# Zero products on TensorE around the phase boundaries of a two-layer decoder kernel, and one projection moved

## The chip, the cores and the metric

One NeuronCore of a Trainium2 chip runs the whole kernel. The metric is the device time of one execution in microseconds (us), the median of several runs; lower is better.

## The reference, cut to what matters

256 tokens of width 1024 pass through two layers. Layer 0 is gated linear attention (GLA), layer 1 a softmax attention with a forget gate (FoX), and each is followed by PEER: every token picks 128 single-neuron experts out of 16,384 by product keys, and takes their rows of two tables.

```python
h = x + gla_mixer(rmsnorm(x), ...)            # q, k, v, r, low-rank decay
h = h + peer_ffn(rmsnorm(h), ...)             # layer 0
k_sh, v_sh, c_sh = shared_kv(h, ...)
h = h + fox_mixer(rmsnorm(h), w_q, w_o, k_sh, v_sh, c_sh)
h = h + peer_ffn(rmsnorm(h), ...)             # layer 1
# peer_ffn, one chunk of 128 tokens:
u = take(u_tab, ids); a = gelu(einsum('cd,chkd->chk', x, u))
v = take(v_tab, ids); out = einsum('chk,chkd->cd', gates * a, v)
```

## The kernel before, in words

The tokens are two tiles of 128, one token to a partition. The kernel goes through four PEER phases, numbered 0 to 3: (layer 0, tile 0), (layer 0, tile 1), (layer 1, tile 0), (layer 1, tile 1). A phase handles 128 slots (experts of every token), in 16 rounds of 8 slots, and a round in two halves of 4 slots, so that a phase has 32 halves, 0 to 31. For each slot GpSimd (POOL) issues an indirect DMA that gathers 128 rows of 4 KB of the u table (L539) and one of the v table (L553) into rings of 8 places. VectorE (DVE) multiplies each u row with the token and sums it (L838). After four slots ScalarE (ACT) applies gelu (L1219), multiplies with the gates (L1224) and, for the slots that TensorE takes, builds a diagonal matrix of the weights (L1232). TensorE (PE) then multiplies that diagonal with the v row into the PSUM pair `acc` (L1648). The slots 2 and 3 of each round go to VectorE instead (L848). So PE has two slots in an even half and four in an odd one; each slot leaves four matmul records, 8 in an even half and 16 in an odd one. A v place is given back by `v_free` at the end of its slot's products, and POOL's next gather into it waits for that.

Everything else (attention, projections, routing) is put between these halves, by a list of calls written out by hand for each engine. Each engine executes its own list in order. In the list of PE, `experts(ph, first, last)` stands for the products of some halves, and it is a loop where there are four or more. `experts_begin` clears `acc` with two products of zeros (L1638) after VectorE has taken the sums of the phase before. `experts_end` closes the sums with two products of zeros (L1658) and raises `acc_full`. VectorE waits for `acc_full` and adds `acc` to `h` (L874), which ScalarE's mean square and then the next phase's norm need; VectorE has the first dot products of the next phase behind it by then, and this add stands ahead of the second half's.

At the beginning of phases 1 and 2 PE has halves 0 and 1, the transposes of the normed rows (L1471), and half 2; ScalarE copies the transposed rows (L1149) before its part of half 2. Behind half 2 come a 16-column product (L1488) and the K, V and Q projections with the halves between them.

SyncE (SP) loads weights in one fixed order, 1 MB blocks into a few places; a load waits until the product that used the place before is done. Tile 1's q projection (`queries_gla(1, "q1")`, L1764) has two such blocks, and is one piece ahead of half 5 of phase 0. Its result is taken by ScalarE after half 5 (`take_q(1)`), and first needed by VectorE in `level_apply(1, 0)`, after half 9. The blocks of the fourth quarter of the queries (`queries(0, 0, 3)`) come behind them in SP's order.

At the very start PE executes 12 products of zeros (L1665, `WARM`), and waits for the first normed rows from VectorE (L606). It transposes them (L1471), ScalarE copies them (L1142), and a 16-column product for the decay (L1488, `low_rank`) follows, then a small one (L1683), then q and k.

PSUM has four pairs of banks; `pair_uses` writes down which product uses which pair in which order.

Of the kernel before, what the change touches and what calls it, by code (L numbers as in the profile page):

```python
# [12 lines left out]

P = 128
D = 1024
WARM = 12
KC = D // P
HALF = 512
TILES = 2
# [11 lines left out]
SUB = 4  # L31
ROUNDS = SLOTS // RING
VEC_SLOTS = [2, 3]
PE_SLOTS = [j for j in range(RING) if j not in VEC_SLOTS]
VEC = len(VEC_SLOTS)
QUARTER = ROUNDS // 4
# [128 lines left out]
def pair_uses():  # L165


    out = []

    def turn(*keys, among=(0, 1, 2)):  # L170
        for key in keys:
            last = next((p for _, p in reversed(out) if p in among), among[-1])
            out.append((key, among[(among.index(last) + 1) % len(among)]))

    turn(("T", "mix0", 0), ("glr", 0), ("z", 0), ("q", 0), ("k", 0), ("T", "mix0", 1))
    for i in range(LEVELS):
        if i % 4 == 0:
            out.append((("v" if i == 0 else "r", 0), 0))
        turn(("level", 0, i), among=(1, 2))
    turn(("o", 0))  # L180
    out += [(("glr", 1), 2), (("v", 1), 3), (("z", 1), 2)]
    turn(("keys", 0, 0), ("keys", 0, 1), among=(0, 1))
    turn(("T", "o0", 0), ("wo", 0, 0), ("T", "ffn0", 0), ("route", 0, 0, 0), among=(0, 1))
    out.append((("r", 1), 2))

    turn(("route", 0, 0, 1), ("k", 1), ("route", 0, 0, 2), ("q", 1), among=(0, 1))
    turn("kdec", "state", *[("level", 1, i) for i in range(LEVELS)], among=(0, 1))
    turn(("o", 1), ("route", 0, 0, 3), ("T", "o0", 1), ("wo", 0, 1), ("T", "ffn0", 1), ("route", 0, 1, 0), ("route", 0, 1, 1),
         among=(0, 1))
    for b in range(TILES):  # L190
        before = (0, 1) if b == 0 else (1, 0)
        out += [(("T", "kv", b), 1), (("fl", b), 0), (("K", b), 1),
                (("route", *before, 2), 0), (("V", b), 1), (("route", *before, 3), 0), (("Q", b), 1)]
        if b == 0:
            out += [(("keys", 1, 0), 0), (("keys", 1, 1), 0)]
        out += [(("att", b, 0), 0), (("att", b, 1), 1), (("T", "o1", b), 0), (("wo", 1, b), 1),
                (("gain", "ffn1", b), 0), (("T", "ffn1", b), 1), (("route", 1, b, 0), 0),
                (("route", 1, b, 1), 1)]
    turn(*[("route", 1, 1, j) for j in range(2, 4)], ("gain", "final", 0), ("gain", "final", 1), among=(0, 1))
    return out  # L200
# [25 lines left out]
def yoco_kernel(nc, a, out):  # L226
# [9 lines left out]
    with ExitStack() as ctx:  # L236
# [97 lines left out]
        def flat(t):  # L334
            return t[:, :, :].rearrange("p a b -> p (a b)")
# [73 lines left out]
        def multiplied(key):  # L409

            return w_used, RELEASE_OF[key] + 1
# [167 lines left out]
        def _(dve):  # L579
# [50 lines left out]
            def level_apply(b, i):  # L630

                m = P >> (i + 1)
                e = scratch[:, (i % 2) * HALF:(i % 2 + 1) * HALF].rearrange("p (n c) -> p n c", c=2 * m)
                x = scratch[:, D + (i % 2) * HALF:D + (i % 2 + 1) * HALF].rearrange("p (n c) -> p n c", c=2 * m)
                kk = qkT[:, b, 1, :, :].rearrange("p h (n c) -> p (h n) c", c=2 * m)
                qq = qkT[:, b, 0, :, :].rearrange("p h (n c) -> p (h n) c", c=2 * m)
                dve.wait_ge(fade_ready, fades(b, i))
                if i >= 2:
                    dve.wait_ge(*full(("level", b, i - 2)))
                nc.vector.tensor_tensor(x[:, :, 0:m], kk[:, :, 0:m], e[:, :, 0:m], ALU.mult)  # L640
                nc.vector.tensor_tensor(x[:, :, m:2 * m], qq[:, :, m:2 * m], e[:, :, m:2 * m], ALU.mult
                                        ).then_inc(faded_ready, 1)
# [10 lines left out]
            def fades(b, i):  # L653

                return b * (LEVELS - 1) + i + 1
# [457 lines left out]
        def _(act):  # L1113
# [121 lines left out]
            def experts(ph, first, last):  # L1235
                quarter = (last - 1) * 4 // HALVES
                act.wait_ge(routed, ph * 4 + quarter + 1)
                in_halves(act, half, ph, first, last)
# [89 lines left out]
            take_k(1)  # L1328
            experts(0, 3, 5)
            take_query(0, 0, 2)  # L1330
            experts(0, 5, 6)
            act.wait_ge(*multiplied(("q1", 1)))
            take_q(1)
            experts(0, 6, 7)
            gate_exp(0, 0, 2)
            act.wait_ge(*full("kdec"))
            frees("kdec", nc.scalar.activation(kdec[:, :, :].rearrange("p h k -> p (h k)"),
# [4 lines left out]
                                                flat(pair_of("state")), ACT.Copy))  # L1342
            for i in range(LEVELS - 1):
                experts(0, 8 + i, 9 + i)
                fade(1, i)
            experts(0, 15, 16)
            nc.scalar.activation(faded_end,
# [96 lines left out]
        def _(pe):  # L1444
# [30 lines left out]
            def clear(bank):  # L1475

                nc.tensor.matmul(bank, zeros16[:, 0:P], zeros16[:, :], start=True, stop=False)
# [159 lines left out]
                for i in range(2):  # L1637
                    nc.tensor.matmul(acc[:, i, :], zeros16[:, 0:P], zeros16[:, :], start=True, stop=False)  # L1638

            def half(ph, r, q):  # L1640

                for k, j in enumerate(PE_SLOTS):
                    if j // SUB != q or is_last(r, j):
                        continue
                    pe.wait_ge(v_loaded[j], r * 16 + 16)
                    pe.wait_ge(diag_ready, r * len(PE_SLOTS) + (k + 1))
                    for i in range(2):
                        ins = nc.tensor.matmul(acc[:, i, :], diag[:, k, :], v_ring[:, j, i * HALF:(i + 1) * HALF],  # L1648
                                               start=False, stop=False)
                    ins.then_inc(v_free, 1)  # L1650

            def experts(ph, first, last):
                in_halves(pe, half, ph, first, last)

            def experts_end(ph):

# [4 lines left out]
            pe.sem_inc(v_free, len(PE_SLOTS))  # L1661

            pe.wait_ge(zeros_ready, 1)
            for i in range(WARM):
                nc.tensor.matmul(acc[:, i % 2, :], zeros16[:, 0:P], zeros16[:, :], start=True, stop=True)  # L1665
            pe.wait_ge(consts, 3)
            transpose_rows(("mix0", 0), rows)
            pe.wait_ge(*freed(("T", "mix0", 0)))
# [15 lines left out]
                                           glrT[:, b * P:(b + 1) * P], start=True, stop=True)  # L1684
                fills(("z", b), ins)

            def queries_gla(b, weights):
                pair = take(("q", b))
                dst = flat(pair)
                clear(pair[:, 0, :])  # L1690
                for i in range(2):
                    last_product_T(weights, i, x_of(("mix0", b)), lambda m, mm: dst[0:mm, m * P:(m + 1) * P], HALF)

            low_rank(0)
            decays(0)
            queries_gla(0, "q")
            pair = take(("k", 0))
            dst = flat(pair)
            clear(pair[:, 0, :])
# [61 lines left out]
            queries(0, 0, 2)  # L1761
            experts(0, 4, 5)
            scores(0, 0, 2)
            queries_gla(1, "q1")  # L1764
            experts(0, 5, 6)

            pe.wait_ge(z_ready, 2)
# [10 lines left out]
                c = slice(g * GDV, (g + 1) * GDV)  # L1778
                ins = nc.tensor.matmul(dst[:, c], kdec[:, g, :], vtok[:, 0, c], start=True, stop=True)
            fills("state", ins)  # L1780
            experts(0, 7, 9)
            for i in range(LEVELS):
                experts(0, 9 + i, 10 + i)
                level(1, i)
# [21 lines left out]
            queries(0, 1, 1)  # L1806
            experts(0, 27, 28)
            scores(0, 1, 1)
            experts(0, 28, HALVES)
            experts_end(0)  # L1810

            for ph, b in ((1, 0), (2, 1)):
                before = PHASES[ph]
                experts_begin(ph)
                experts(ph, 0, 2)
                transpose_rows(("kv", b), rows)
                experts(ph, 2, 3)
                pe.wait_ge(kvT_ready, b + 1)
# [63 lines left out]
                queries(1, b, 1)  # L1882
                experts(ph, 27, 28)
                scores(1, b, 1)
                experts(ph, 28, HALVES)
                experts_end(ph)

            experts_begin(3)
# [35 lines left out]
```

## Time and profile before

| what | value |
|---|---|
| median of 3 runs | 1652.01 us (1648.18 to 1653.13) |
| the profiled execution, its own time | 1647.44 us |
| its span, first to last instruction | 1645.7 us |
| PE busy | 1257.7 us, 76% |
| VectorE busy | 1113.6 us, 68% |
| ScalarE busy | 514.8 us, 31% |
| GpSimd busy | 1009.2 us, 61% |
| moved by DMA | 623.57 MB, mean 379 GB/s |
| mean granted TensorE clock | 0.882 of full |

A row of a timeline gives the start in us, the duration in us, the engine and line, the operation, output and inputs, how many instructions are merged, and in brackets the idle time of the engine before it with what ended it. PEclk in a windows row is the granted TensorE clock as a share of 2.4 GHz: 1.00 is 2.4 GHz and 0.50 is 1.2 GHz. Matmul durations are modelled, and the last record of a piece reaches a little past the start of what follows, so the distance between starts is the safer price of a product.

### The profile page before, as it was taken

The numbers are of one execution on the slowest core, as the hardware profiler recorded it, in microseconds if no ns is written. First come the engines' busy times: TensorE is split into PE (matmuls) and PEld (weight loads), VectorE is DVE, ScalarE is ACT, GpSimd is POOL, SyncE is SP. The second block draws the span as 40 slices with busy tenths as digits, with TensorE's granted clock in tenths as the row PEclk, the third lists the DMA queues.
The fourth block names the chain that finished last, engine by engine and source line by source line (L and its number), as shares of the span: only waits on it lengthen the run. The fifth ranks groups of instructions, "written<-read, shape, count | busy, mean of one in ns | idle before, by whom it ended". The sixth has DMA issues, their size and how long they took to land.

```text
span 1645.7 us, 15625 instructions
## 1 busy us (share of the span) xinstructions
PE 1257.7 (76%) x4534; PEld 703.5 (43%) x4560; DVE 1113.6 (68%) x2405; ACT 514.8 (31%) x1398; POOL 1009.2 (61%) x1061
## 2 busy tenths in 40 slices
PE   8988877677855897786896598988888676766664
PEld 6555533343532555543362274744445244322221
DVE  3338777757678756756469758764658879855556
ACT  4222235422223312344213431245322222322222
POOL 3007757765667563675666755566567766777774
PEclk9999998888987898988998799998899888788877
DMA  9349999999999899999999999999899999999997
GB/s 375 83 145 345 416 418 419 418 413 340 415 418 420 308 363 377 417 419 361 390 415 419 418 358 418 419 419 362 300 418 417 419 381 372 388 418 418 419 420 294
DMA packets 186333, 623.57 MB, mean 379 GB/s; under 512 B 25600, under 2 KB 25600, under 8 KB 186256
## 3 DMA queue, kind: packets, MB, share of 16 engines
q0 software_dynamic: 147456, 536.94, 82.1%
q1 hardware_dynamic: 38800, 85.71, 13.7%
q8 instruction: 35, 0.57, 0.1%
q14 instruction: 42, 0.34, 0.1%
HBM read 621.53 MB, written 1.05 MB: 378 GB/s over the span
## 4 chain that ended last, share of the span: by engine, by line
PE 42%; DVE 22%; DMA 18%; issue 7%; ACT 5%; POOL 5%; DVEq 0%; SPq 0%; ACTq 0%
PE acc L1648 22%; DMA u_ring<-in_peer_u,ids 13%; DVE u_ring L838 11%; PE pair L1501 6%; DVE h L848 6%; PE pair L1573 5%; PE pair L1488 5%; POOL v_ring L553 4%; DMA wbuf<-in_peer_w_q 2%; ACT L1219 2%; DMA wbuf<-in_fox_w_o 1%; ACT weights_s L1224 1%; POOL u_ring L539 1%; ACT diag L1232 1%; DVE scratch L702 1%
## 5 line engine op out<-in xcount | busy, mean ns | idle before, releaser
L1648 PE MATMUL acc<-v_ring,diag 128*128 128x512 f32 x1524 | 781.4, 670 | 312.9 <-ACT diag L1232 309.5
L838 DVE SCALAR_TENSOR_TENSOR u_ring<-u_ring,pair 128x1024 f32<-128x1024 f32 x508 | 601.2, 1217 | 219.6 <-DMA u_ring<-in_peer_u,ids 214.9
L553 POOL DMA_INDIRECT v_ring<-in_peer_v,ids x512 | 495.9, 969 | 346.8 <-PE acc L1648 237.6
L539 POOL DMA_INDIRECT u_ring<-in_peer_u,ids x512 | 500.3, 977 | 270.2 <-issue 233.9
L1648 PEld LDWEIGHTS acc<-v_ring,diag 128*128 128x128 f32 x1524 | 320.6, 217 | 721.1 <-issue 582.2
L1219 ACT ACTIVATE gelus<-dots 128x4 f32<-128x4 f32 x128 | 26.5, 207 | 585.5 <-DVE u_ring L838 585.1
L848 DVE SCALAR_TENSOR_TENSOR h<-v_ring,weights_s,h 128x1024 f32<-128x1024 f32 x128 | 164.2, 1283 | 18.0 <-ACT weights_s L1224 11.3
L1232 ACT ACTIVATE diag<-ident,weights_s 128x128 f32<-128x128 f32 x381 | 125.3, 391 | 7.0
L1219 ACT ACT_TABLE_LOAD x56 | 71.8, 1283 | 161.7 <-DVE u_ring L838 161.2
L1573 PE MATMUL pair<-xT,wbuf 128*128 128x128 f32 x896 | 107.9, 283 | 15.1 <-DMA wbuf<-in_peer_w_q 13.2
L1573 PEld LDWEIGHTS pair<-xT,wbuf 128*128 128x128 f32 x896 | 106.9, 199 | 18.7 <-DMA wbuf<-in_peer_w_q 14.7
L1224 ACT ACTIVATE weights_s<-gelus,gates 128x1 f32<-128x1 f32 x512 | 109.1, 283 | 8.7 <-ACT gelus L1219 3.3
L1501 PE MATMUL pair<-wbuf,xT 128*128 128x512 f32 x184 | 82.5, 596 | 7.8 <-DMA wbuf<-in_kv_w 4.5
L698 DVE MAX8 top<-pair 128x8 f32<-128x128 f32 x64 | 15.0, 286 | 61.6 <-PE pair L1590 61.6
L1501 PEld LDWEIGHTS pair<-wbuf,xT 128*128 128x128 f32 x184 | 34.3, 190 | 52.4 <-issue 39.7
L838 DVE DVE_READ_ACCUMULATOR u_ring<-u_ring,pair 128x1 f32 x508 | 41.7, 82 | 0.0
L802 DVE TENSOR_REDUCE neg_max<-pair 128x2 f32<-128x256 f32 (+1 forms) x16 | 8.9, 555 | 46.4 <-PE pair L1603 46.4
L647 DVE COPY_PREDICATED late<-masks,pair 128x512 f32<-128x512 uint8 x16 | 11.6, 724 | 37.5 <-PE pair L1530 37.5
L1488 PE MATMUL pair<-gain,wbuf 128*128 128x128 f32 x256 | 31.4, 285 | 5.4 <-DMA wbuf<-in_fox_w_q 5.4
L1174 ACT ACTIVATE queryT<-pair 128x512 f32<-128x512 f32 x16 | 9.5, 592 | 83.0 <-PE pair L1573 83.0
L1488 PEld LDWEIGHTS pair<-gain,wbuf 128*128 128x128 f32 x256 | 31.0, 201 | 8.3 <-DMA wbuf<-in_fox_w_q 7.0
L691 DVE TENSOR_TENSOR h<-h,pair 128x1024 f32<-128x1024 f32 x4 | 4.9, 1220 | 40.7 <-PE pair L1501 40.7
(199 smaller groups left out, 1058.9 us busy)
## 6 DMA issues: line engine op xcount, KB each, us to landing
wbuf<-in_peer_w_q SPq DMA_DIRECT2D x24, 1024.0 KB, 12.2
wbuf<-in_kv_w SPq DMA_DIRECT2D x10, 1024.0 KB, 9.8
u_ring<-in_peer_u,ids POOLq DMA_INDIRECT x512, 8.7
v_ring<-in_peer_v,ids POOLq DMA_INDIRECT x512, 8.5
wbuf<-in_fox_w_q SPq DMA_DIRECT2D x8, 1024.0 KB, 9.8
wbuf<-in_fox_w_o SPq DMA_DIRECT2D x8, 1024.0 KB, 10.3
wbuf<-in_gla_w_o SPq DMA_DIRECT2D x7, 1024.0 KB, 8.3
wbuf<-in_gla_w_in SPq DMA_DIRECT2D x6, 1024.0 KB, 10.3
```

Of the source, the lines that this page charges most:

```text
L539: pool.indirect_dma_start(u_ring[:, j, :], None, u_rows, bass.IndirectOffsetOnAxis(ap=ids[:, b, at:at + 1], axis=0)).then_inc(u_loaded[j], 16)
L553: pool.indirect_dma_start(v_ring[:, j, :], None, v_rows, bass.IndirectOffsetOnAxis(ap=ids[:, b, at:at + 1], axis=0)).then_inc(v_loaded[j], 16)
L702: ins = nc.vector.match_replace(work[:, g, :], vals[:, g, 0:8], src[:, g, :], LOW)
L838: nc.vector.scalar_tensor_tensor(out=u_ring[:, j, :], in0=u_ring[:, j, :], scalar=1.0, in1=near, op0=ALU.mult, op1=ALU.mult, accum_out=dot ...
L848: nc.vector.scalar_tensor_tensor(out=h[:, b, :], in0=v_ring[:, jv, :], scalar=weights_s[:, jv:jv + 1], in1=h[:, b, :], op0=ALU.mult, op1=A ...
L1219: nc.scalar.activation(gelus[:, s], dots[:, s], ACT.Gelu).then_inc(dots_free, 1)
L1224: ins = nc.scalar.activation(weights_s[:, j:j + 1], gelus[:, j:j + 1], ACT.Copy, scale=gates[:, b, bass.ds(r * RING + (j - ph * SLOTS), 1)])
L1232: nc.scalar.activation(diag[:, k, :], ident[:, :], ACT.Copy, scale=weights_s[:, j:j + 1]).then_inc(diag_ready, 1)
L1488: ins = nc.tensor.matmul(dst(m // P, mm), w[:, k, m:m + mm], x[:, c], start=(n < P and c == 0), stop=last)
L1501: ins = nc.tensor.matmul(dst[:, o, :], x[:, c, :], w[:, k, o * HALF:(o + 1) * HALF], start=(c == 0), stop=(c == KC - 1))
L1573: ins = nc.tensor.matmul(dst[:, 0, m * P:(m + 1) * P], w[:, k, m * P:(m + 1) * P], x[:, c, :], start=False, stop=(c == KC - 1 and m == 3))
L1648: ins = nc.tensor.matmul(acc[:, i, :], diag[:, k, :], v_ring[:, j, i * HALF:(i + 1) * HALF], start=False, stop=False)
```

## The change

Three things are changed. First, PE executes products of zeros at more places: 20 instead of 12 at the start; in halves 28 to 31 of phases 0, 1 and 2, and in halves 0 and 1 of phases 1 and 2, nine behind each of the two slots of an even half and four behind each of the four slots of an odd one, added into `acc`; and 20 into a free PSUM pair between `experts_end` of phases 0 and 1 and the next `experts_begin`. A product of zeros is 128 columns of bf16 zeros against 512, as in the first 12. Second, tile 1's q is multiplied in two parts, the first ahead of half 7 and the second ahead of half 8 of phase 0, behind the product called "state"; ScalarE takes it after half 8, and VectorE waits for that in `level_apply(1, 0)`. Third, the order of the uses of the PSUM pairs follows. `SOME` is defined and not used.

```diff
-WARM = 12
+WARM = 20
...
+FULL, SOME = (9, 4), (5, 2)
...
-    turn(("route", 0, 0, 1), ("k", 1), ("route", 0, 0, 2), ("q", 1), among=(0, 1))
-    turn("kdec", "state", *[("level", 1, i) for i in range(LEVELS)], among=(0, 1))
+    turn(("route", 0, 0, 1), ("k", 1), ("route", 0, 0, 2), among=(0, 1))
+    turn("kdec", "state", ("q", 1), *[("level", 1, i) for i in range(LEVELS)], among=(0, 1))
...
+                if i == 0:
+                    dve.wait_ge(*freed(("q", b)))
...
-            experts(0, 5, 6)
-            act.wait_ge(*multiplied(("q1", 1)))
-            take_q(1)
-            experts(0, 6, 7)
+            experts(0, 5, 7)
...
             for i in range(LEVELS - 1):
                 experts(0, 8 + i, 9 + i)
+                if i == 0:
+                    act.wait_ge(*multiplied(("q1", 1)))
+                    take_q(1)
                 fade(1, i)
...
+            def warm(dst, n, start=False):
+                for i in range(n):
+                    nc.tensor.matmul(dst[:, i % 2, :], zeros16[:, 0:P], zeros16[:, :], start=start, stop=start)
+
-            def half(ph, r, q):
+            def half(ph, r, q, more=(0, 0)):
...
                     ins.then_inc(v_free, 1)
+                    warm(acc, more[q])
-            def experts(ph, first, last):
-                in_halves(pe, half, ph, first, last)
+            def experts(ph, first, last, more=(0, 0)):
+                in_halves(pe, lambda ph, r, q: half(ph, r, q, more), ph, first, last)
...
-            queries_gla(1, "q1")
             experts(0, 5, 6)
...
             fills("state", ins)
-            experts(0, 7, 9)
+            queries_gla(1, "q1", [0])
+            experts(0, 7, 8)
+            queries_gla(1, "q1", [1])
+            experts(0, 8, 9)
...
-            experts(0, 28, HALVES)
+            experts(0, 28, HALVES, FULL)
             experts_end(0)
             for ph, b in ((1, 0), (2, 1)):
                 before = PHASES[ph]
+                pe.wait_ge(*freed(("route", *before, 0)))
+                warm(pair_of(("route", *before, 0)), 20, True)
                 experts_begin(ph)
-                experts(ph, 0, 2)
+                experts(ph, 0, 2, FULL)
...
-                experts(ph, 28, HALVES)
+                experts(ph, 28, HALVES, FULL)
                 experts_end(ph)
```

## Rows read from the trace of the kernel before

**Rows 1.** The chain that ended last, shares of the span by engine and line.

```profile
PE 42%; DVE 22%; DMA 18%; issue 7%; ACT 5%; POOL 5%; DVEq 0%; SPq 0%; ACTq 0%
...
PE acc L1648 22%; DMA u_ring<-in_peer_u,ids 13%; DVE u_ring L838 11%; PE pair L1501 6%; DVE h L848 6%; PE pair L1573 5%; PE pair L1488 5%; POOL v_ring L553 4%; DMA wbuf<-in_peer_w_q 2%; ACT L1219 2%; DMA wbuf<-in_fox_w_o 1%; ACT weights_s L
```

**Rows 2.** Windows: span, then busy of PE, PEld, DVE, ACT, POOL; PEclk, DMA share, GB/s.

```profile
150.00:370.00 220.00, 163.75 (x605) 95.09 (x608) 160.48 (x363) 78.44 (x200) 151.70 (x158) 0.88 1.03 417
...
390.00:540.00 150.00, 103.03 (x325) 53.21 (x327) 112.47 (x251) 40.81 (x117) 97.10 (x100) 0.86 1.03 418
...
540.00:600.00 60.00, 53.66 (x285) 36.98 (x286) 30.24 (x60) 20.26 (x63) 34.56 (x36) 0.94 0.87 304
```

**Rows 3.** Timeline of PE at the start.

```profile
1.37 4.91 PE L1665 MATMUL acc<-zeros 128*128 128x512 bf16 x12 [1.37 <-POOL zeros L497]
...
9.14 1.94 PE L1471 MATMUL pair<-ident,rows 128*128 128x128 f32 x8 [2.87 <-DVE rows L606]
...
12.19 3.59 PE L1488 MATMUL pair<-xT,narrow 128*16 128x128 f32 x16 [1.11 <-ACT xT L1142]
```

**Rows 4.** Windows of all engines, the start.

```profile
9.20:15.90 6.70, 5.47 (x24) 3.70 (x24) 0.00 (x0) 1.10 (x2) 5.51 (x11) 0.50 1.05 404
```

**Rows 5.** Timeline of PE, later pieces at the full clock.

```profile
520.34 0.61 PE L1638 MATMUL acc<-zeros 128*128 128x512 bf16 x2 [1.39 <-DVE h L874]
...
520.78 3.60 PE L1648 MATMUL acc<-v_ring,diag 128*128 128x512 f32 x8
...
542.86 1.04 PE L1471 MATMUL pair<-ident,rows 128*128 128x128 f32 x8
...
556.09 1.92 PE L1488 MATMUL pair<-xT,narrow 128*16 128x128 f32 x16
```

**Rows 6.** The chain in order of time: sixteen products at the full clock.

```profile
565.69 6.87 PE acc L1648 x16
```

**Rows 7.** Timeline of PE around tile 1's q.

```profile
200.57 5.33 PE L1488 MATMUL pair<-xn,wbuf 128*128 128x128 f32 x32 [3.66 <-DMA wbuf<-in_gla_w_in]
...
227.20 8.80 PE L1648 MATMUL acc<-v_ring,diag 128*128 128x512 f32 x16 [2.65 <-ACT diag L1232]
```

**Rows 8.** Timeline of SP in phase 0.

```profile
205.92 6.56 SPq L465 DMA_DIRECT2D wbuf<-in_peer_w_q  x2
```

**Rows 9.** Timeline of PE, end of phase 0.

```profile
471.17 3.70 PE L1648 MATMUL acc<-v_ring,diag 128*128 128x512 f32 x8 [2.80 <-ACT diag L1232]
...
487.22 8.71 PE L1648 MATMUL acc<-v_ring,diag 128*128 128x512 f32 x16 [12.35 <-ACT diag L1232]
...
496.27 3.70 PE L1648 MATMUL acc<-v_ring,diag 128*128 128x512 f32 x8 [0.34 <-ACT diag L1232]
...
508.51 10.01 PE L1648 MATMUL acc<-v_ring,diag 128*128 128x512 f32 x16 [8.54 <-ACT diag L1232]
```

**Rows 10.** Timeline of PE, end of phase 1.

```profile
887.42 13.42 PE L1648 MATMUL acc<-v_ring,diag 128*128 128x512 f32 x24 [8.63 <-ACT diag L1232]
...
906.17 9.15 PE L1648 MATMUL acc<-v_ring,diag 128*128 128x512 f32 x16 [5.33 <-ACT diag L1232]
```

**Rows 11.** Timeline of PE, end of phase 2.

```profile
1282.88 11.97 PE L1648 MATMUL acc<-v_ring,diag 128*128 128x512 f32 x24 [8.77 <-ACT diag L1232]
...
1300.96 9.73 PE L1648 MATMUL acc<-v_ring,diag 128*128 128x512 f32 x16 [6.11 <-ACT diag L1232]
```

**Rows 12.** Timeline of DVE, end of phase 0.

```profile
519.06 1.22 DVE L874 TENSOR_TENSOR h<-h,acc 128x1024 f32<-128x1024 f32 x1 [3.51 <-PE acc L1658]
```

**Rows 13.** Timeline of PE, beginning of phase 1.

```profile
533.66 9.37 PE L1648 MATMUL acc<-v_ring,diag 128*128 128x512 f32 x16 [9.29 <-ACT diag L1232]
...
549.73 6.43 PE L1648 MATMUL acc<-v_ring,diag 128*128 128x512 f32 x8 [5.82 <-ACT diag L1232]
```

**Rows 14.** Timeline of PE, beginning of phase 2.

```profile
930.47 8.94 PE L1648 MATMUL acc<-v_ring,diag 128*128 128x512 f32 x16 [9.29 <-ACT diag L1232]
...
946.10 6.22 PE L1648 MATMUL acc<-v_ring,diag 128*128 128x512 f32 x8 [5.82 <-ACT diag L1232]
```

More of the change, by code:

```diff
@@ L1663, in _ @@
             pe.wait_ge(zeros_ready, 1)
-            for i in range(WARM):
-                nc.tensor.matmul(acc[:, i % 2, :], zeros16[:, 0:P], zeros16[:, :], start=True, stop=True)
+            warm(acc, WARM, True)
             pe.wait_ge(consts, 3)
@@ L1685, in decays, with queries_gla @@
                 fills(("z", b), ins)
[L1687 to L1691, printed above, removed]
+            def queries_gla(b, weights, parts):
+                if 0 in parts:
+                    clear(take(("q", b))[:, 0, :])
+                dst = flat(pair_of(("q", b)))
+                for i in parts:
                     last_product_T(weights, i, x_of(("mix0", b)), lambda m, mm: dst[0:mm, m * P:(m + 1) * P], HALF)
@@ L1695, in _ @@
             decays(0)
-            queries_gla(0, "q")
+            queries_gla(0, "q", range(2))
             pair = take(("k", 0))
```

## The prediction

> **What bounds the kernel now.** I read the chain of waits first. PE has 42% of it, VectorE 22% and DMA 18%, and the products of the experts alone 22% [rows 1]. No single engine bounds it, so each stretch has to be looked at for itself, and the windows do that. From 150 to 370 us and from 390 to 540 us DMA moves 417 and 418 GB/s, and the transfers set the pace; from 540 to 600 us, the beginning of phase 1, it moves 304 while PE is busy for 53.66 of 60 us [rows 2]. There PE's own list is the bound, and DMA waits for the places that PE gives back. Then I read PE's timelines where zeros are added, with two questions: at which clock do the real products run, and does the engine wait for them or they for it? The zeros are there in order of the list, so where PE arrives late already, each of them is a delay.
>
> **The price of one product of zeros.** At the start the 12 take 4.91 us, most of them at half rate, about 0.43 us each [rows 3]. At 2.4 GHz two of them begin at 520.34 and the next product at 520.78, so 0.22 us each [rows 5]. An even half gets 18 of them, 3.96 us, an odd one 16, 3.52 us, at the full clock. The real work at the full clock is 6.87 us for the 16 records of an odd half [rows 6] and so 3.43 for 8. A filled odd half is 10.39 us long, a filled even one 7.39. Here the Trainium skill states the rule that speaks against the change (TensorE: Matmul & The Clock Gate, section on what each phase is for): matmuls stay in program order, and only weight loads are pulled ahead. The trace agrees in that the two zeros at 520.34 stand ahead of the half that begins at 520.78 [rows 5].
>
> **The start: -2.6 us.** The transposes begin at 9.14 after 2.87 us of idling and take 1.94 us, the 16 products behind them 3.59 [rows 3], and the clock is 0.50 from 9.2 to 15.9 us [rows 4]. The same work takes 1.04 and 1.92 us at the full clock [rows 5], so 0.90 and 1.67 us are to be had, 2.57 together. The eight more zeros begin where the twelve end, at 6.28, and take 8 x 0.22 = 1.8 us; they are over at 8.1, ahead of the transposes, and delay nothing. The chain goes on from there over q and k into a PE that is never idle, so the gain stays. The other bound is 0, if the clock falls in the 1.1 us ahead of the transposes or in those of ScalarE's copy. I take 2.6, since the gaps left are much shorter than 2.87.
>
> **Tile 1's q: 0.** PE today waits 3.66 us for the first block [rows 7] and again for the second, and half 5 stands behind. These waits are worth nothing by themselves: DMA moves 417 GB/s all over this stretch [rows 2], and its bytes stay the same. A full rate of 421 instead would give 220 x (1 - 417/421) = 2.1 us, and this is the bound on the gain. At the new place PE is idle for 2.65 us ahead of half 7 [rows 7]. A part is 16 products with two records each, and the first one takes 5.33 us with a wait in them [rows 7]; twice that, 10.7 us, is the bound on the loss, if DMA did not cover any of it. On SP nothing is added, but the two blocks of the fourth quarter of queries, issued from 205.92 today [rows 8], move some 25 us back; they lie idle until those queries, over 100 us later. On ScalarE the wait for q's product now stands ahead of the first decay exponential, `fade(1, 0)`, for which VectorE waits in `level_apply(1, 0)`, as it now does for q's copy; that is a half later, about 10 us, so both have time. I take 0, the nearest row being the one of DMA.
>
> **The ends of phases 0, 1, 2: +5.8 us.** VectorE stands idle for 3.51 us ahead of the sum of phase 0 at 519.06, until PE's last half is through [rows 12]. So PE's last half is on the path. It takes 10.01, 9.15 and 9.73 us today, partly at the half clock [rows 9, 10, 11]. Filled and at the full clock it takes 10.39: later by 0.4, 1.2 and 0.7, or 2.3 in sum. Zeros buy the faster products and then cost more than they bought. To this comes a late arrival. In phase 0, half 29 begins at 487.22 and takes 8.71 + 3.52, so half 30 begins at 499.5, not 496.27, and ends at 506.8, still ahead of the 508.51 at which half 31's diagonals are ready [rows 9]: 0. In phase 1 halves 29 and 30 begin at 887.42 and take 13.42 in one piece; with 34 zeros, 7.48 us, they end at 908.3, against 906.17: +2.1 [rows 10]. In phase 2 the same from 1282.88 gives 11.97 + 7.48, so 1302.3 against 1300.96: +1.4 [rows 11]. Together 5.8. The low bound is 2.3, with no late arrival; the high one is 9.3, if one filled last half also begins at the half clock and loses what a filled half 1 would, 3.5 us.
>
> **The beginnings of phases 1 and 2: +4.7 us.** The 20 zeros take 4.4 us from `acc_full` on, and `acc` is free about 1.4 us after it, so half 0 is 3.0 us late and ends, filled, 12.2 us after `acc_full`. Half 1 begins 14.7 us after it (518.95 to 533.66 [rows 13]), because of VectorE and ScalarE, so half 0's lateness is covered, and PE is idle for 2.5 us. Half 1 takes 9.37 and 8.94 us today, beginning at the low clock after 9.29 us of idling [rows 13, 14]. If the clock holds it takes 10.39, +1.0 and +1.45; if not, 3.52 more than today. After 2.80 us of idling eight records took 3.70 us, at the full clock [rows 9]; after 2.65 us sixteen took 8.80, partly at the half clock [rows 7]. So it goes either way, and I take the middle, 2.35 each. The transposes stand behind half 1, then ScalarE's two copies, and then half 2, for which PE today idles 5.82 us and which then takes 6.43 and 6.22 us, not 3.43 [rows 13, 14]. There are no zeros in that gap, so the clock falls there as it does today, and what I would most like to gain, 3.0 and 2.8 us, is not touched. Bounds: 2.45 and 7.0.
>
> **The sum.** -2.6 + 0 + 5.8 + 4.7 = +7.9 us. The profiled execution took 1647.4 us and would take 1655.3; it lies 4.6 below the median of the runs, 1652.0, which is what is compared, and from there the sum gives 1659.9. With all costs at their low bounds it is 0.0 (-2.6 - 2.1 + 2.3 + 2.4), 1652; at the high ones +16.3 from the boundaries (9.3 + 7.0) and 0 from the start, or 1668, and up to 10.7 more if q were uncovered, which DMA's steady 417 makes unlikely. A measurement of this kernel can tell about 0.3%, 5 us, from no change.
>
> **Rivals.** *The clock is held through half 2, and the zeros lie in waits.* Then half 2 gives back 3.0 and 2.8 us, the start 2.6, and the filled halves cost nothing since VectorE and DMA set the time around them: -8.4, 1643.6 us. This is the other side. It needs PEclk at 1.00 ahead of half 2 of phases 1 and 2 (around 549 and 946 us), across a gap of 5.82 us, and this point decides. Against it speaks that after 5.33 and 6.11 us of idling sixteen records took 9.15 and 9.73 us [rows 10, 11]; for it, that the zeros before the gap are dense. The Trainium skill's table on why this matters (TensorE: Matmul & The Clock Gate) advises to leave no long gaps between bursts of matmuls, which is for this case; the change leaves this gap open, and the rows of today show the fall. 0.15.
>
> *The delays at the boundaries are absorbed.* The queue of DMA is deep (417 to 418 GB/s up to 540 us [rows 2]), and VectorE's idle 3.51 us could shrink by other work instead of growing. Then only the start is left, 1649.4 us, or a part of the delays beside it. For it speaks that gathers already issued go on; against it, that VectorE and PE themselves wait for each other here and DMA falls to 304 GB/s behind it. 0.33.
>
> *The zeros at the start don't hold the clock.* Then the change doesn't do there what it says, and all else stands: +10.5, 1662.5 us. It lies in the range of the forecast and is part of its 0.52.
>
> **How the numbers follow.** The forecast, PE later at every boundary, has 0.52, and 0.07 of it falls short of 5 us. Slower by over 0.3%: 0.45. Within: 0.30 from the absorbed delays, 0.07 from the forecast, 0.37 together. Faster: 0.15, and 0.03 from the absorbed case with a gain in DMA at the q: 0.18. The predicted time is the forecast's, 1660. Its own range is 1652 to 1668. The range for 8 in 10 reaches down to 1646, over the absorbed case and into part of the fast one, and up to 1667.
>
> **What would show it.** Right: transposes of 1.0 us at 9.1 us and PEclk 1.00 behind them; q's product in PE's gap ahead of half 7 with DMA at the same rate; the last half of phases 0 to 2 at 10 us or more with the zeros in it, and VectorE idle for 4 us or more ahead of its sum; half 1 of phases 1 and 2 at 10.4 us or over; half 2 still near 6 us. Wrong: a last half that ends earlier after its diagonals than today, PEclk 1.00 ahead of half 2, or a DMA rate from 540 to 600 us above 304 GB/s.

## The result, and the profile after

The changed kernel is slower: 1657.29 us median of 13 runs (1653.63 to 1660.09), against 1648.75 us for the kernel before in 13 runs of the same time (1646.35 to 1653.13). The ratio is 1.005, with a 95% interval of 1.0039 to 1.0061, so +8.5 us. The forecast was +7.9 us and 1660; the kernel before came out 3.3 us below the 1652.0 from which that was counted.

The profiled execution has a span of 1656.1 us, 10.4 more than before. Its page begins so:

```profile
span 1656.1 us, 16292 instructions
...
PE 1327.1 (80%) x4880; PEld 733.5 (44%) x4880; DVE 1114.1 (67%) x2405; ACT 514.8 (31%) x1398; POOL 1009.4 (61%) x1061
```

PE has 69 us more of work, about what the 320 added products of zeros take at 0.22 us, and the other engines have what they had. Now PE's timeline at the start:

```profile
1.38 6.93 PE L1647 MATMUL acc<-zeros 128*128 128x512 bf16 x20 [1.38 <-POOL zeros L499]
8.71 1.06 PE L1475 MATMUL pair<-ident,rows 128*128 128x128 f32 x8 [0.41 <-DVE rows L608]
10.89 1.92 PE L1492 MATMUL pair<-xT,narrow 128*16 128x128 f32 x16 [1.11 <-ACT xT L1146]
```

The transposes and the 16-column product run at the full clock, 1.06 and 1.92 us for 1.94 and 3.59 [rows 3], and q's product begins at 14.48 instead of 17.45 us. Next the end of phase 2, PE's timeline, from the first slot of half 29 to the zeros behind half 31:

```profile
1290.85 3.78 PE L1657 MATMUL acc<-v_ring,diag 128*128 128x512 f32 x4 [4.87 <-ACT diag L1236]
1294.43 1.91 PE L1647 MATMUL acc<-zeros 128*128 128x512 bf16 x4
...
1311.42 1.88 PE L1657 MATMUL acc<-v_ring,diag 128*128 128x512 f32 x4
1313.14 1.03 PE L1647 MATMUL acc<-zeros 128*128 128x512 bf16 x4
1314.00 1.88 PE L1657 MATMUL acc<-v_ring,diag 128*128 128x512 f32 x4
...
1321.74 0.59 PE L1668 MATMUL acc<-zeros 128*128 128x512 bf16 x2
```

From half 29's first product on PE never idles again until the end of the phase, 31 us later. The last half is 10.3 us long, from 1311.42 to 1321.74, against 9.73 [rows 11]; it has no wait in front of it, where before it had 6.11 us of idling. VectorE waits for it. Its sums of phases 0, 1 and 2, each from a timeline of VectorE:

```profile
516.70 1.22 DVE L878 TENSOR_TENSOR h<-h,acc 128x1024 f32<-128x1024 f32 x1 [4.07 <-PE acc L1668]
919.43 1.22 DVE L878 TENSOR_TENSOR h<-h,acc 128x1024 f32<-128x1024 f32 x1 [5.79 <-PE acc L1668]
1322.44 1.22 DVE L878 TENSOR_TENSOR h<-h,acc 128x1024 f32<-128x1024 f32 x1 [6.49 <-PE acc L1668]
```

The three waits were 3.51 [rows 12], 2.64 and 3.21 us before: 7.0 us more in sum. The beginning of phase 1, PE's timeline:

```profile
526.55 2.10 PE L1647 MATMUL acc<-zeros 128*128 128x512 bf16 x9
531.29 3.06 PE L1657 MATMUL acc<-v_ring,diag 128*128 128x512 f32 x4 [2.64 <-ACT diag L1236]
534.15 1.66 PE L1647 MATMUL acc<-zeros 128*128 128x512 bf16 x4
...
543.38 1.04 PE L1475 MATMUL pair<-ident,rows 128*128 128x128 f32 x8
550.24 6.48 PE L1657 MATMUL acc<-v_ring,diag 128*128 128x512 f32 x8 [5.83 <-ACT diag L1236]
```

Half 1 begins after 2.64 us of idling, its first four records take 3.06 us and not 1.7, and it lasts 12.1 us, to 543.38, against 9.37 [rows 13]. Half 2 behind it still idles 5.83 us and takes 6.48 us, as before. The windows of all engines over the long stretches:

```profile
150.00:370.00 220.00, 165.17 (x608) 94.86 (x606) 160.24 (x350) 76.18 (x192) 152.68 (x157) 0.86 1.02 415
390.00:540.00 150.00, 123.05 (x439) 62.08 (x438) 111.86 (x248) 40.32 (x115) 93.39 (x97) 0.93 1.03 414
540.00:600.00 60.00, 53.87 (x290) 37.08 (x289) 27.36 (x50) 20.26 (x63) 32.88 (x35) 0.94 0.84 290
```

From 390 to 540 us the granted clock went from 0.86 to 0.93 of full, and nothing came of it: DMA moved 418 GB/s there and now 414 [rows 2]. From 540 to 600 us it moves 290, not 304; counted over 60 us from the transposes of each kernel it is 294 for 306, and 353 for 376 in phase 2.

### The profile page after: what moved, and what is told of

Read it like the earlier page. It is cut to its first block, busy times and chain, and to the rows that moved or that the text cites. A ratio compares the mean times of both kernels' runs of the same rounds, so it can differ in the third digit from the quotient of the medians.

```text
span 1656.1 us, 16292 instructions
## 1 busy us (share of the span) xinstructions
PE 1327.1 (80%) x4880; PEld 733.5 (44%) x4880; DVE 1114.1 (67%) x2405; ACT 514.8 (31%) x1398; POOL 1009.4 (61%) x1061
## 3 DMA queue, kind: packets, MB, share of 16 engines
q1 hardware_dynamic: 38800, 85.71, 13.6%
## 4 chain that ended last, share of the span: by engine, by line
PE 42%; DVE 23%; DMA 18%; issue 7%; POOL 5%; ACT 5%; DVEq 0%; SPq 0%; ACTq 0%
PE acc L1657 21%; DMA u_ring<-in_peer_u,ids 13%; DVE u_ring L842 11%; PE pair L1505 6%; DVE h L852 6%; PE pair L1492 4%; POOL v_ring L555 4%; PE pair L1577 4%; DMA wbuf<-in_peer_w_q 2%; PE acc L1647 2%; POOL u_ring L541 2%; ACT L1223 1%; DMA wbuf<-in_fox_w_o 1%; ACT weights_s L1228 1%; ACT diag L1236 1%
## 5 line engine op out<-in xcount | busy, mean ns | idle before, releaser
L1577 PEld LDWEIGHTS pair<-xT,wbuf 128*128 128x128 f32 x896 | 105.6, 197 | 19.2 <-DMA wbuf<-in_peer_w_q 15.2
L1647 PE MATMUL acc<-zeros 128*128 128x512 bf16 x292 | 77.4, 405 | 1.4 <-POOL zeros L499 1.4
L1647 PEld LDWEIGHTS acc<-zeros 128*128 128x128 bf16 x292 | 30.2, 104 | 59.0 <-issue 37.6
L651 DVE COPY_PREDICATED late<-masks,pair 128x512 f32<-128x512 uint8 x16 | 11.6, 725 | 35.6 <-PE pair L1534 35.6
## 6 DMA issues: line engine op xcount, KB each, us to landing
wbuf<-in_gla_w_in SPq DMA_DIRECT2D x6, 1024.0 KB, 10.9
```

Of the source, the lines that this page charges most:

```text
L1577: ins = nc.tensor.matmul(dst[:, 0, m * P:(m + 1) * P], w[:, k, m * P:(m + 1) * P], x[:, c, :], start=False, stop=(c == KC - 1 and m == 3))
L1647: nc.tensor.matmul(dst[:, i % 2, :], zeros16[:, 0:P], zeros16[:, :], start=start, stop=start)
```

## Where the time went, stretch by stretch

The profile has marks that every version passes: PE's transposes of the normed rows and VectorE's sum at a phase's end. The table has the distance between their starts in us, each read from the timelines of one profiled execution. The versions to the right are the experiments below: the zeros at the ends alone, those at the beginnings alone, the ends without the last half, and all blocks in waits. Only the changed kernel and the last one have 20 zeros at the start.

```
stretch                                   before change ends begins not-last gaps
start to transposes, layer 0 tile 0        101.9   98.9 102.9 101.4  100.6   99.7
to transposes, layer 0 tile 1              322.1  322.2 321.6 322.2  324.7  324.3
to the sum of phase 0                       95.0   95.5  95.7  94.9   92.6   92.6
to the transposes behind half 1, phase 1    23.8   26.7  23.5  26.7   23.3   21.6
to the layer 1 transposes of phase 1       286.8  286.7 286.2 287.0  286.1  284.7
to the sum of phase 1                       86.2   89.3  89.6  86.5   86.1   84.2
to the transposes behind half 1, phase 2    23.4   26.7  23.6  26.7   23.6   21.5
to the layer 1 transposes of phase 2       286.2  286.4 285.8 285.9  285.9  286.1
to the sum of phase 2                       85.8   89.9  90.0  86.6   86.5   84.4
to the sum of phase 3                      327.1  326.2 326.4 326.5  326.5  324.2
```

In the changed kernel the start gives 3.0 us. The ends of the phases cost 0.5 + 3.1 + 4.1 = 7.7, the beginnings 2.9 + 3.3 = 6.2, and everything else, q's stretch with it, stays within 1 us: -3.0 + 7.7 + 6.2 = +10.9, of which the long stretches take back some 0.7; 10.4 was measured in this pair of executions, and 8.5 between the medians.

A column is one execution, and the kernel before scatters too. In the seven profiled executions in which the end of phase 0 is that of the kernel before, its stretch takes 92.9 to 95.0 us, and 95.0 is the one in the table; so the change costs 0.5 to 2.6 us there. The same stretch of phase 1 takes 86.1 to 86.5, that of phase 2 85.8 to 86.6. The kernel before of the table took 1647.44 us by its own time, and the medians that the experiments are compared with lie from 1647.78 to 1651.47, so a column and a ratio can differ by some 4 us.

## The experiments

The theory was the prediction's, called A in the expectations: a product of zeros costs where PE arrives late and gives where it lies in a wait. The rivals were B, that the moved q is what costs; C, that PE's lateness is absorbed by DMA; and D, that any product of zeros costs as such. A fifth, E, comes with its experiment. The diffs are cut to the lines that matter, what stands behind # is a remark, and the helper `warm` and the parameter `more` of `experts` come with each experiment that uses them.

**The start alone.**

```diff
-WARM = 12
+WARM = 20
```

> Only the start of the change: 20 products of zeros for 12. Theory A (a zero costs where PE arrives late, and gives where it lies in a wait): 2.6 to 3.0 us faster than before, transposes at about 8.7 us in about 1.05 us, and no later start of anything. Rival B (the zeros are harmless or useless, the moved q is what costs): 0.

Measured: 1646.27 us against 1647.78, ratio 0.9991 (0.9981 to 1.0002), not told apart from no change, though on the side expected. PE's timeline:

```profile
8.87 1.06 PE L1471 MATMUL pair<-ident,rows 128*128 128x128 f32 x8 [1.38 <-DVE rows L606]
11.05 3.17 PE L1488 MATMUL pair<-xT,narrow 128*16 128x128 f32 x16 [1.11 <-ACT xT L1142]
```

The transposes are fast and the 16-column product behind them is not. The granted clock is 1.00 through the gap, up to 11.5 us, and 0.50 from 11.6 on: it fell half a microsecond after the product had begun. So the gain at the start is 1.4 us in this execution (100.5 for 101.9) and 3.0 in the changed kernel's. The start scatters with 12 zeros as well. In the nine profiled executions with 12, the transposes take 1.94 us in five and 1.06 to 1.29 in four, the 16-column product takes 3.3 to 3.6 in all, and q's product begins at 17.3 us on average; in the five with 20 the transposes take 1.06 in all, the product 1.92 in three and 3.2 and 3.4 in two, and q's begins at 15.2. The zeros give about 2.1 us. The next stretch, bound by DMA, was 325.8 us here; over all versions it scatters from 321.4 to 325.8, and can hide such a gain in one execution.

**The moved q alone.** The changed kernel without any added zeros, with 12 at the start.

```diff
-            queries_gla(1, "q1")
             experts(0, 5, 6)
...
-            experts(0, 7, 9)
+            queries_gla(1, "q1", [0])
+            experts(0, 7, 8)
+            queries_gla(1, "q1", [1])
+            experts(0, 8, 9)
```

> Only tile 1's q in two parts ahead of halves 7 and 8 of phase 0, no added zeros. Theory A: within 1.5 us of before, because DMA moves about 417 GB/s over this stretch in any case. Rival B: 5 to 10 us slower, all or most of what the change costs.

Measured: 1648.0 against 1647.78 us, ratio 1.0 (0.9988 to 1.0011). Rival B falls. PE no longer stands still for the weights:

```profile
220.81 3.73 PE L1492 MATMUL pair<-xn,wbuf 128*128 128x128 f32 x32
226.60 7.11 PE L1657 MATMUL acc<-v_ring,diag 128*128 128x512 f32 x16 [2.06 <-ACT diag L1236]
233.54 3.73 PE L1492 MATMUL pair<-xn,wbuf 128*128 128x128 f32 x32
```

Each part takes 3.73 us with no wait in it, and DMA moves 417 GB/s from 150 to 370 us, as before [rows 2]. The 3.66 us and more that PE waited for weights were worth nothing.

**The zeros at the ends of phases alone**, and **those at the beginnings alone.**

```diff
-            experts(0, 28, HALVES)
+            experts(0, 28, HALVES, FULL)      # and in phases 1 and 2
```

> Only the zeros behind the slots of halves 28 to 31 of phases 0, 1 and 2. Theory A: 5.8 us slower than before (2.3 to 9.3), and the sum of a phase at VectorE 1 to 3 us later after the diagonals of the last half. Rival B: within 1.5 us.

```diff
+                pe.wait_ge(*freed(("route", *before, 0)))
+                warm(pair_of(("route", *before, 0)), 20, True)
                 experts_begin(ph)
-                experts(ph, 0, 2)
+                experts(ph, 0, 2, FULL)
```

> Only the 20 zeros behind the end of phases 0 and 1 and the zeros behind the slots of halves 0 and 1 of phases 1 and 2. Theory A: 4.7 us slower (2.4 to 7.0); half 1 takes 10.4 to 12.9 us, and half 2 still begins at the half clock. Rival B: within 1.5 us.

Measured: 1657.36 us, ratio 1.0056 (1.0037 to 1.0075), for the ends, and 1655.53 us, 1.0051 (1.0033 to 1.0069), for the beginnings, against 1647.78. In microseconds that is 6 to 12 and 5 to 11, so each of them alone costs about as much as the change as a whole. By the profiled executions they are 0.7 + 3.4 + 4.2 = 8.3 and 2.9 + 3.3 = 6.2, plus 0.8 at the last end in the second, which is within the scatter of that stretch. So the costs add up in the stretches: 8.3 + 6.2 - 3.0 is 11.5, for the 10.9 of the table. By the medians they don't: 9.6 for the ends, 7.7 for the beginnings and 1.5 off at the start make 15.8 us, and the whole change cost 8.5. Only with all three at the low ends of their intervals do they meet it (6.1 + 5.4 - 3.1 = 8.4), and why the parts look dearer than the whole stays open. As to rival C, neither lateness is absorbed.

**Only the 20 zeros behind the end of phases 0 and 1.**

```diff
+                pe.wait_ge(*freed(("route", *before, 0)))
+                warm(pair_of(("route", *before, 0)), 20, True)
                 experts_begin(ph)
```

> The kernel before with only the 20 zeros between the end of phases 0 and 1 and the next beginning. Theory A: half 0 begins 3 us later and ends before half 1 can begin, so within 1.5 us of before, and half 1 still begins at the half clock and takes 9 to 10 us. Rival: half 0's late release of its places starves the gathers, 2 us slower or more.

Measured: 1649.45 against 1649.27 us, ratio 0.9998 (0.9984 to 1.0013). They are covered, as forecast, and by themselves useless. PE's timeline:

```profile
517.53 4.48 PE L1644 MATMUL pair<-zeros 128*128 128x512 bf16 x20
...
522.28 3.60 PE L1654 MATMUL acc<-v_ring,diag 128*128 128x512 f32 x8
532.40 9.39 PE L1654 MATMUL acc<-v_ring,diag 128*128 128x512 f32 x16 [6.52 <-ACT diag L1233]
```

Half 0 ends at 525.7, and 6.52 us of idling still stand ahead of half 1, which takes its 9.4 us.

**The ends without the last half.**

```diff
-            experts(0, 28, HALVES)
+            experts(0, 28, HALVES - 1, FULL)  # and in phases 1 and 2
+            experts(0, HALVES - 1, HALVES)
```

> The kernel before, with the change's zeros behind the slots of halves 28, 29 and 30 of phases 0 to 2, and none in half 31. It splits the cost of the ends in two. Theory A1 (late arrival and the last half's own zeros both count, as in the sum): half 31 begins 0, 2.1 and 1.4 us late but at the full clock, takes 6.9 us, and the sum comes 3, 0 and 1 us sooner than today; the time is 0 to 5 us below before and 8 or more below the version with zeros in all four halves. Theory A2 (the late arrival is most of the cost): 2 us slower than before or more.

Measured: 1642.97 against 1649.27 us, ratio 0.997 (0.9952 to 0.9988): faster. The zeros of the last half of three phases make the difference between +0.56% and -0.30%. The end of phase 2 in PE's timeline:

```profile
1299.85 2.10 PE L1644 MATMUL acc<-zeros 128*128 128x512 bf16 x9
1301.79 7.03 PE L1654 MATMUL acc<-v_ring,diag 128*128 128x512 f32 x16
1308.65 0.59 PE L1665 MATMUL acc<-zeros 128*128 128x512 bf16 x2
```

Half 31 stands right behind half 30's zeros and takes 6.9 us. In the table the three end stretches are 3.1, 3.5 and 3.5 us shorter than with zeros in it, near the price of 16 zeros at the full clock, 3.5 us, each time. Against the kernel before they are -2.4, -0.1 and +0.7, for -3, 0 and -1 expected: what the full clock gives is used up by the late arrival in phases 1 and 2, and kept in phase 0, where there is none. Some of the -2.4 is the scatter of that stretch; from half 31's first record to VectorE's sum it is 7.7 us here and 9.3 to 10.6 in the seven executions without zeros there, so 1.6 to 2.9 us. Theory A1 holds against A2, which had at least 2 us slower. But the three stretches account for 1.8 us and the interval of the runs is 2.0 to 7.9, so not all of the gain is located.

**A block of zeros in a wait instead of zeros between the slots.** Three experiments, one for each wait: ahead of the last half of phases 0 to 2, ahead of half 1 of phases 1 to 3, and ahead of half 2 of phases 1 and 2.

```diff
-            experts(0, 28, HALVES)            # phase 1: 20, phase 2: 24 zeros
+            experts(0, 28, HALVES - 1)
+            warm(acc, 36)
+            experts(0, HALVES - 1, HALVES)
```

> The kernel before, with 36, 20 and 24 zeros in one block ahead of the last half of phases 0, 1 and 2, in PE's idle time there (8.5, 5.3 and 6.1 us today; 0.22 us each), and none behind slots. Theory A (a zero that lies in a wait is free and keeps the clock, one behind a slot delays): the last half takes 6.9 us, not 10.0, 9.2 and 9.7, the sum at VectorE comes that much sooner, and the time falls by up to 8.3 us, at least by 3. Rival C (PE's lateness at the boundaries is absorbed by DMA; what costs in the change is the work of PE's queue itself): within 1.5 us. Rival D (any product of zeros costs as such): slower by 2 us or more.

```diff
-                experts(ph, 0, 2)             # phase 3 alike
+                experts(ph, 0, 1)
+                warm(acc, 38)
+                experts(ph, 1, 2)
```

> The kernel before, with 38 zeros in one block ahead of half 1 of phases 1, 2 and 3, in the 9.3 us of idling there. Theory A: half 1 takes 6.9 us, not 9.4 and 8.9, the transposes come 2 to 2.5 us sooner, the time falls by 4 to 7 us. Rival C: within 1.5 us. Rival D: slower.

```diff
                 transpose_rows(("kv", b), rows)
+                warm(acc, 23)
                 experts(ph, 2, 3)
```

> The kernel before, with 23 zeros behind the transposes of phases 1 and 2, in the 5.8 us of idling ahead of half 2, the gap that the change leaves open. Theory A: half 2 takes 3.5 us, not 6.4 and 6.2, and the time falls by 5.8 us, at least by 3. Rival C: within 1.5 us. Rival D: slower.

Measured, against 1651.47 us: 1645.97, ratio 0.9966 (0.9944 to 0.9987), so 5.6 us; 1642.78, ratio 0.9945 (0.9927 to 0.9962), 9.1 us; and 1646.31, ratio 0.9971 (0.9957 to 0.9985), 4.8 us. All three are faster, each by more than the 1.5 us that C allowed, and rivals C and D fall with them: a product of zeros that lies in a wait has no price of its own. The second gave more than the 4 to 7 us forecast, but its interval begins at 6.3.

**All three, with 20 zeros at the start.**

> The three kinds of blocks in PE's idle time together, and 20 zeros for 12 at the start; q as before, none behind slots. Theory A: the gains add, 15 to 22 us faster than before, about 1627 to 1633 us. Rival C: within 3 us of before. Rival D: slower.

Measured: 1629.15 against 1651.47 us, ratio 0.9864 (0.9841 to 0.9887), 22 us faster. PE's timeline at the same place as above:

```profile
509.07 7.03 PE L1654 MATMUL acc<-v_ring,diag 128*128 128x512 f32 x16
515.93 0.59 PE L1665 MATMUL acc<-zeros 128*128 128x512 bf16 x2
...
521.79 8.37 PE L1644 MATMUL acc<-zeros 128*128 128x512 bf16 x38
531.29 7.11 PE L1654 MATMUL acc<-v_ring,diag 128*128 128x512 f32 x16 [1.14 <-ACT diag L1233]
538.24 1.04 PE L1472 MATMUL pair<-ident,rows 128*128 128x128 f32 x8
539.11 5.13 PE L1644 MATMUL acc<-zeros 128*128 128x512 bf16 x23
545.11 3.67 PE L1654 MATMUL acc<-v_ring,diag 128*128 128x512 f32 x8 [0.87 <-ACT diag L1233]
```

Here each block ends at most 1.1 us before the product behind it is released, and each product is at the full clock: the last half 6.9 us for 10.0, half 1 6.95 for 9.37, half 2 3.6 for 6.43 [rows 9, 13]. The windows of the same execution say what it is worth:

```profile
538.00:549.00 11.00, 10.13 (x43) 4.72 (x42) 9.39 (x19) 5.88 (x23) 7.77 (x8) 1.00 1.02 419
540.00:600.00 60.00, 58.82 (x308) 39.01 (x307) 35.16 (x71) 19.47 (x61) 37.42 (x41) 1.00 0.95 359
```

DMA moves 359 GB/s from 540 to 600 us, not 304. Over 60 us from the transposes it is 360 for 306, and 407 for 376 in phase 2. The reading, which no run separates, is that PE gives places back sooner and the transfers go on. The column of the table adds up to 15 us and not 22: the profiled execution is the slowest of its six, 3.4 us above their median, and the one of the kernel before is 4.0 below the median that this one is compared with.

**A gap for which nobody waits.** Rival E was that a higher clock is worth time wherever it is. Its test is the version with all three kinds of blocks, and 34 zeros more ahead of half 29 of phases 0 to 2.

```diff
-            experts(0, 28, HALVES - 1)
+            experts(0, 28, 29)
+            warm(acc, 34)
+            experts(0, 29, HALVES - 1)
```

> All blocks in idle time, 20 zeros at the start, and 34 more zeros ahead of half 29 of phases 0 to 2. Half 29 then takes 6.9 us for 8.8 to 10, but nobody waits for it: half 31's diagonals come when DMA and VectorE let them. Theory A: within 2 us of the version without these (about 1629 us). Rival E (a higher clock is worth time wherever it is): 4 us faster or more.

Measured: 1628.87 us, ratio 0.9874 (0.9853 to 0.9895) to the kernel before; without these zeros 1629.15 and 0.9864. Half 29 takes 7.11 us in all three phases, and the time is the same within the intervals. Yet the test is not a clean one. In phase 1 the faster half let the block of 20 zeros begin and end sooner, and left a wait of 2.75 us behind it. PE's timeline, first without the zeros ahead of half 29, then with them:

```profile
893.82 4.48 PE L1644 MATMUL acc<-zeros 128*128 128x512 bf16 x20
899.48 7.11 PE L1654 MATMUL acc<-v_ring,diag 128*128 128x512 f32 x16 [1.18 <-ACT diag L1233]
```

```profile
889.23 4.26 PE L1644 MATMUL acc<-zeros 128*128 128x512 bf16 x19
896.24 8.80 PE L1654 MATMUL acc<-v_ring,diag 128*128 128x512 f32 x16 [2.75 <-ACT diag L1233]
```

The last half lost 1.7 us by it, and its end stretch takes 86.4 us for 84.2. In phases 0 and 2, where the block still ended in time, the end stretches take 93.1 for 92.6 and 83.5 for 84.4. So the stretches show no gain near the 4 us of rival E. The runs by themselves don't exclude it: each interval is some 3.5 us to either side, and 1.7 us were lost in phase 1.

**The best version**: all blocks, the moved q, and 30 zeros ahead of the last half of phase 3.

```diff
-            experts(3, HALVES - 2, HALVES)
+            experts(3, HALVES - 2, HALVES - 1)
+            warm(acc, 30)
+            experts(3, HALVES - 1, HALVES)
```

> All blocks in idle time, 20 zeros at the start, tile 1's q moved as in the change, and 30 zeros ahead of the last half of phase 3, where PE idles for 7.4 us and VectorE waits for the last sum. Theory A: the last four records take 1.8 us, not 3.6, and the two closing zeros 0.4, not 0.8: 2 us faster than the version without the tail, about 1627 us; the moved q adds nothing.

Measured: 1626.49 against 1649.27 us, ratio 0.9863 (0.9843 to 0.9883): 22.8 us below the kernel before, and 31 below the changed one by the medians. The tail in PE's timeline, where the kernel before had the four records in 3.46 us behind 8.41 us of idling:

```profile
1609.57 6.42 PE L1647 MATMUL acc<-zeros 128*128 128x512 bf16 x29
1616.40 1.96 PE L1657 MATMUL acc<-v_ring,diag 128*128 128x512 f32 x4 [0.40 <-ACT diag L1236]
1618.19 0.59 PE L1668 MATMUL acc<-zeros 128*128 128x512 bf16 x2
```

The stretch of phase 3 is 322.2 us here and 324.2 without the tail's zeros. From the first of the last four records to VectorE's sum it is 3.4 for 4.75 us, so 1.3 of the 2 us expected are shown at the place. In the ratio to the kernel before, 0.9863 for 0.9864, the two are not told apart.

## Why the prediction was right

The mechanism was right, zeros in program order that come where PE is already late, and the total owes something to luck. In the profiled pair the boundaries cost 13.9 us and not 10.5, which with the start is +10.9 for the +7.9 of the sum; the long stretches and the difference between profiled executions and medians brought that back to 8.5. The prediction itself gave this outcome 0.52.

**The start, -2.6:** measured -3.0 in the changed kernel's execution, -1.4 with the start alone, and 2.1 between the means of all executions with 20 and with 12. The transposes were fast in all five executions with 20 zeros; the gap ahead of them was 0.4 to 1.5 us there and 2.2 to 3.2 with 12. The 16-column product behind ScalarE's copy, 1.11 us, was at the full clock in three of the five. The lower bound of 0 did not occur.

**Tile 1's q, 0:** shown by its own run, 1.0 (0.9988 to 1.0011), and by the stretch of 322.2 for 322.1 us.

**The ends, +5.8:** measured +7.7 in the stretches of the changed kernel, 8.3 with the ends alone. The step by step part is right in kind: the last half is filled and later, VectorE waits 7.0 us more, and phase 0 costs 0.5 for 0.4 in this pair (up to 2.6 by the scatter above), since half 30 is through before the diagonals. Phase 1 came at 3.1 for 3.3. Phase 2 was mis-sized, 4.1 for 2.1: there half 29 began at 1282.88 in the kernel before and had the full clock from 1285.9 on, 3.0 us later; in the changed one it began at 1290.85 and was at the half clock until 1296, over 5 us. The windows, first of the kernel before, then of the changed one:

```profile
1279.00:1285.60 6.60, 2.72 (x4) 1.18 (x5) 6.43 (x24) 3.72 (x10) 5.07 (x6) 0.50 1.03 422
1285.90:1294.80 8.90, 8.90 (x21) 3.61 (x19) 8.36 (x27) 1.75 (x7) 6.25 (x7) 1.00 1.03 420
```

```profile
1291.00:1296.00 5.00, 5.00 (x8) 1.92 (x9) 4.90 (x13) 1.96 (x4) 3.78 (x5) 0.50 1.03 419
1296.20:1300.00 3.80, 3.80 (x12) 1.80 (x11) 3.63 (x20) 1.75 (x7) 0.99 (x2) 0.95 1.03 420
```

The sum had added zeros to the old duration as if the clock's course would stay: halves 29 and 30 with their zeros took 20.6 us, from 1290.85 to 1311.42, and not 19.45. The duration was also that of a lucky execution. Halves 29 and 30 of phase 2 took 11.97 us there, but 13.2 to 13.6 in eight of the nine other versions that have no zeros in them; without blocks a wait of 4 us and more stood behind them, so it did not show in its time. Of the rest, 0.8 us lie ahead of half 29, which begins 57.5 us after the layer 1 transposes in the kernel before and 58.3 in the changed one; without any zeros at the ends this goes from 57.3 to 58.8, so it is scatter and no cost of the change.

**The beginnings, +4.7:** measured +6.2. The term that was mis-sized is the middle between a held and a fallen clock. In both phases the clock fell, though not in the 2.64 us of idling ahead of half 1: the granted clock was full all through them, and fell 0.7 us after half 1 had begun, at 531.29 and 934.04. Windows of the changed kernel:

```profile
529.00:532.00 3.00, 0.71 (x2) 0.49 (x3) 2.68 (x7) 2.92 (x10) 2.08 (x4) 1.00 1.05 382
532.00:535.00 3.00, 3.00 (x5) 0.79 (x4) 2.86 (x6) 0.03 (x1) 2.39 (x3) 0.50 0.96 359
```

So it was near the upper bound, 3.5 each, both times. A gap that ends at the full clock is not yet a gap that was bridged. That half 0's lateness of 3 us is covered is shown by the 20 zeros alone, and that half 2 stays at 6.4 us by the profile.

**Program order.** The same kind of zeros, 68 in each of three phases, cost 9 us behind the slots of the last four halves, and 20 to 36 in one block in front of the last half give 5.6. In the rows of phase 2's end the second slot of half 31 begins 2.58 us after the first, at 1314.00, and 0.86 us of that are the four zeros between them. This is what the Trainium skill's rule says, that matmuls stay in program order (TensorE: Matmul & The Clock Gate, section on what each phase is for). The trace agrees.

**The rival of the held clock** needed the full clock ahead of half 2, and the change, which leaves 5.83 us open there, did not bring it. The experiment that closes this gap gave 4.8 us of the 5.8 that this rival put on it, so the mechanism is real and the change misses it. **The rival of absorbed delays** fell at every boundary: the stretches of each end and beginning lengthen, and none of the long ones behind them shortens by more than 0.9 us.

## What to carry to other kernels

In this kernel the products of zeros that keep TensorE's clock up paid in one block inside a wait, sized to end just before the wait does, and ahead of work that another engine waits for. The size depends on what stands in front: with a faster half ahead of it, a block of 20 ended 2.75 us too soon and the half behind it lost 1.7 us. Behind each piece of real work they make every later piece late by their own length, and can use up more than the clock gives. Before filling a gap, read who waits for the product behind it: zeros ahead of half 29, the weights' wait of q, and a granted clock raised from 0.86 to 0.93 over 150 us showed no gain. And read a duration that a sum rests on in more than one execution: here the same two halves took 12.0 or 13.6 us.

## What the runs showed that was not expected

The gains of the separate blocks did not show in the same stretch in each execution. With zeros ahead of half 1 alone, the stretch behind the transposes of phase 1 was 288.8 us and not 286.8, and took 2.0 of the 2.3 us back, and in phase 2 it did not (284.4 for 286.2 us). And the stretch between the first two layer 0 transposes scattered by 4 us among versions that are the same there. What decides this in a stretch where DMA is full was not tried, so it stays open.
